# SSD scan of a hybrid encoder: decay difference and mask built in PSUM, heads in column pairs, product with C B^T on VectorE and GpSimd

## The chip, the cores and the metric

One core of one Trainium2 chip runs one launch of the whole program. The metric is device time in microseconds; the time before is the median of 3 runs, 1529.13 us (1528.3 to 1532.02).

## What is computed

Four layers over 256 tokens of width 1024. The mixers are, in order, Mamba-2 SSD, sliding-window attention, chunked attention, SSD again; each layer ends with a grouped top-2 mixture of experts. The change touches the SSD mixer alone. The reference, cut to it:

```python
z, xbc, dt_raw = split(x @ w_in)                  # z: 2048, xbc: 2048 + 2*4*128, dt: 32
xbc = silu(causal_depthwise_conv(xbc, taps=4) + conv_b)
xs, bs, cs = split(xbc)                           # 32 heads of 64; 4 groups of B, C with 128 states
dt = softplus(dt_raw + dt_bias); a = -exp(a_log)
acs = cumsum(dt * a)                              # per head
xdt = xs * dt
y = scan(...)                                     # y[l] = sum_{s<=l} (C_l . B_s) exp(acs_l - acs_s) xdt_s
y = (y + xs * d_skip) * silu(z)
y = y * rsqrt(mean(y*y over each of 4 groups) + eps) * norm_w
return y @ w_out
```

The kernel doesn't carry a state from chunk to chunk. It forms the whole causal 256 x 256 matrix of a head at once: rows are the source tokens s (two blocks of 128), columns the target tokens l. The first block has 256 columns, the second only the last 128 (those before are all masked), so that one head is one tile of 128 partitions x 384 columns (`SC`).

## The kernel before

All engines run hand-written instruction streams joined by semaphores; nothing is scheduled by a planner. Each queue is in program order. In an SSD layer (`ssd(L)` exists once for each engine):

*Projections.* 20 units of 1 MB of weights come in through SyncE's DMA queue into a ring. Each unit is two tiles of 128 x 1024. ScalarE rounds a tile to float32r (`tile_hi`, line 784), VectorE subtracts for the remainder (`tile_lo`, line 1032), TensorE multiplies three combinations (`project_in`, line 407). Units 0 to 11 give B, C and x before the convolution, units 12 to 19 give z. In between stand `dt`, its running sum (lines 449 to 454: into `ps[5]` with tokens on partitions, into `ps[6]` with heads on partitions; VectorE copies the first to `dts[:, 7]` and the second, split in two float32r parts, to `acT`, 64 partitions x 384) and the four products C B^T (into `ps[4]` to `ps[7]`), which VectorE multiplies with the triangular mask `triu` into `cbm`.

*Transposes.* After the last projection TensorE transposes x after the convolution, eight groups of four 128 x 128 (line 477), and VectorE multiplies each group with dt into `xdt` (line 1161). Group q + 4 uses the PSUM bank of group q.

*Scan.* For each of the 32 heads, in a pipeline over three PSUM banks and three buffers (`HB`):
- TensorE, `bc(h)` (line 487): one product of `pick` (a column of the identity, broadcast) with `acT` puts acs_l on all partitions;
- VectorE (lines 1193 and 1195): subtracts acs_s and takes the minimum with 0, into `seg`, in two instructions;
- ScalarE (line 846): exponential, into `dec`;
- GpSimd (line 1420): `dec` times `cbm` of the group, into `mm_`;
- TensorE, `yh(h)` (lines 500 and 501): two float32 products with `xdt`, 64 columns of weights each, into one half of the partitions of a bank that four heads share.

`bc(h+3)` is issued ahead of `yh(h)`. Every four heads VectorE gates two column tiles (`gating`, lines 1169 and 1171: the skip term and silu(z)), ScalarE squares them (`square`, line 871), and every eight heads TensorE sums the squares of a group over partitions (`sumsq`, line 511), all in the same queues as the heads. Behind the last head stand the gating of columns 14 and 15, the reciprocal root of group 0 (`group_root`, line 1180), four `group_norm` (line 1184), and the output projection (`project_out`, line 423), which needs all four banks back and the first normalised tiles. ScalarE's loads of its function table stand before the first exponential and before the first root (line 864).

## Time and profile before

| | before |
|---|---|
| median of 3 runs | 1529.13 us |
| profiled execution | 1527.99 us, of which the span 1526.2 |
| mean granted TensorE clock | 0.869 |
| PE busy | 1334.3 us |
| DVE busy | 668.8 us |
| ACT busy | 507.7 us |
| POOL busy | 82.4 us |
| line 1420 (product with C B^T, GpSimd) | 64 x 996 ns |
| line 1032 (remainder of a weight tile, VectorE) | 154 x 1224 ns |

PE is TensorE's matrix products, PEld its loads of weights, DVE VectorE, ACT ScalarE, POOL GpSimd. The times come from one profiled execution; the granted clock is given as a share of 2.4 GHz. In the page's 40 slices the scans lie in slices 4 to 6 and 33 to 35.

### The profile page before, as it was taken

The numbers are of one execution on the slowest core, as the hardware profiler recorded it, in microseconds if no ns is written. First come the engines' busy times: TensorE is split into PE (matmuls) and PEld (weight loads), VectorE is DVE, ScalarE is ACT, GpSimd is POOL, SyncE is SP. The second block draws the span as 40 slices with busy tenths as digits, with TensorE's granted clock in tenths as the row PEclk, the third lists the DMA queues.
The fourth block names the chain that finished last, engine by engine and source line by source line (L and its number), as shares of the span: only waits on it lengthen the run. The fifth ranks groups of instructions, "written<-read, shape, count | busy, mean of one in ns | idle before, by whom it ended". The sixth has DMA issues, their size and how long they took to land.

```text
span 1526.2 us, 18231 instructions
## 1 busy us (share of the span) xinstructions
PE 1334.3 (87%) x7008; PEld 920.3 (60%) x7008; DVE 668.8 (44%) x1385; ACT 507.7 (33%) x910; POOL 82.4 (5%) x110
## 2 busy tenths in 40 slices
PE   6999879699968886999598887999799989879995
PEld 6998457544457454544497455544499955655542
DVE  3985657511154436111441435211479556663113
ACT  3554334222134332211242332221355433432221
POOL 1000520000010000000000000000000025000000
PEclk8999789699978567999799567899899978978998
DMA  7445003689922017699462118499435420074991
GB/s 290 167 169 191 1 1 123 263 332 424 401 83 84 0 33 298 269 418 424 101 211 94 38 50 324 191 413 425 174 129 184 167 83 1 30 301 169 409 426 70
DMA packets 48328, 303.75 MB, mean 199 GB/s; under 512 B 6850, under 2 KB 10114, under 8 KB 13170
## 3 DMA queue, kind: packets, MB, share of 16 engines
q1 hardware_dynamic: 44848, 291.00, 48.4%
q0 software_dynamic: 3104, 11.14, 2.7%
q8 instruction: 56, 0.92, 0.2%
q10 hardware_dynamic: 290, 0.44, 0.1%
q14 instruction: 30, 0.25, 0.0%
HBM read 299.94 MB, written 2.62 MB: 198 GB/s over the span
## 4 chain that ended last, share of the span: by engine, by line
PE 73%; DVE 11%; issue 9%; ACT 4%; POOL 2%; DMA 1%; DVEq 0%; POOLq 0%; ACTq 0%
PE ps L407 15%; PE ps L656 14%; PE ps L423 8%; PE ps L683 8%; PE ps L639 5%; PE ps L693 4%; PE ps L549 2%; PE ps L585 2%; PE ps L605 2%; PE ps L500 2%; PE ps L568 2%; POOL arena L1420 1%; PE ps L567 1%; DVE x L1077 1%; DVE tile_lo L1032 1%
## 5 line engine op out<-in xcount | busy, mean ns | idle before, releaser
L407 PE MATMUL ps<-xt_parts,tile_hi 128*128 128x256 f32 x1696 | 311.4, 285 | 17.5 <-DVE tile_lo L1032 17.2
L407 PEld LDWEIGHTS ps<-xt_parts,tile_hi 128*128 128x128 f32 x1696 | 267.6, 193 | 19.9 <-issue 14.8
L1032 DVE TENSOR_TENSOR tile_lo<-ring,tile_hi 128x1024 fp32r<-128x1024 f32 x154 | 188.2, 1224 | 166.4 <-ACT tile_hi L784 164.9
L784 ACT ACTIVATE tile_hi<-ring 128x1024 fp32r<-128x1024 f32 x154 | 163.0, 1063 | 236.1 <-PE ps L407 162.5
L407 PE MATMUL ps<-xt_parts,tile_lo 128*128 128x256 f32 x848 | 240.6, 284 | 0.0
L656 PE MATMUL ps<-ring,xg 128*64 128x512 f32 x1024 | 225.4, 592 | 0.0
L407 PEld LDWEIGHTS ps<-xt_parts,tile_lo 128*128 128x128 f32 x848 | 163.3, 193 | 0.0
L656 PEld LDWEIGHTS ps<-ring,xg 128*64 128x64 f32 x1024 | 73.4, 137 | 143.8 <-issue 143.7
L423 PE MATMUL ps<-tile_hi,lhs_parts 128*128 128x512 f32 x384 | 128.8, 413 | 16.7 <-issue 11.3
L1370 DVE TENSOR_TENSOR y_lo<-ps,y_hi 128x512 fp32r<-128x512 f32 x64 | 44.3, 692 | 202.8 <-ACT y_hi L980 202.8
L683 PE MATMUL ps<-ring,hT 128*64 128x512 f32 x512 | 116.9, 598 | 3.8 <-ACT hT L975 3.8
L1360 DVE SCALAR_TENSOR_TENSOR hbuf<-sil,gate_slot,ps 128x256 f32<-128x256 f32 x32 | 15.4, 481 | 195.4 <-ACT sil L968 195.4
L423 PEld LDWEIGHTS ps<-tile_hi,lhs_parts 128*128 128x128 f32 x384 | 75.6, 197 | 41.5 <-issue 20.9
L393 PE MATMUL ps<-ident,x 128*128 128x128 f32 x128 | 31.1, 426 | 66.2 <-DVE x L1077 56.7
L1420 POOL TENSOR_TENSOR arena<-arena 128x384 f32<-128x384 f32 x64 | 62.7, 996 | 341.7 <-ACT arena L846 336.3
L968 ACT ACTIVATE sil<-ps 128x256 f32<-128x256 f32 x32 | 12.3, 385 | 202.8 <-PE ps L656 202.8
L423 PE MATMUL ps<-tile_lo,lhs_parts 128*128 128x512 f32 x192 | 78.6, 410 | 0.0
L639 PE MATMUL ps<-disp,x_hi 128*128 128x256 f32 x256 | 61.5, 325 | 14.6 <-DVE disp L1338 12.7
L683 PEld LDWEIGHTS ps<-ring,hT 128*64 128x64 f32 x512 | 33.9, 136 | 63.7 <-issue 54.8
L393 PEld LDWEIGHTS ps<-ident,x 128*128 128x128 f32 x128 | 25.3, 224 | 72.0 <-DVE x L1077 62.5
L980 ACT ACTIVATE y_hi<-ps 128x512 fp32r<-128x512 f32 x64 | 38.2, 598 | 82.8 <-PE ps L683 82.8
L1128 DVE SCALAR_TENSOR_TENSOR arena<-arena,par 128x256 f32<-128x256 f32 x144 | 63.3, 481 | 1.7
(225 smaller groups left out, 1777.2 us busy)
## 6 DMA issues: line engine op xcount, KB each, us to landing
ring<-in_moe_w SPq DMA_DIRECT2D x192, 1024.0 KB, 9.4
ring<-in_ssd_w_in SPq DMA_DIRECT2D x40, 1024.0 KB, 4.9
ring<-in_ssd_w_out SPq DMA_DIRECT2D x16, 1024.0 KB, 4.8
ring<-in_ca_w_in SPq DMA_DIRECT2D x12, 1024.0 KB, 9.7
ring<-in_swa_w_in SPq DMA_DIRECT2D x6, 1024.0 KB, 11.3
ring<-in_swa_w_out SPq DMA_DIRECT2D x4, 1024.0 KB, 4.9
ring<-in_ca_w_out SPq DMA_DIRECT2D x4, 1024.0 KB, 4.8
ln_gb<-in_ln_mix_g POOLq DMA_DIRECT2D x4, 512.0 KB, 4.2
```

Source lines behind the costliest of these rows:

```text
L393: t = pe.transpose(ps[k // 2][:, c:c + P], x[:, tt, k * P:k * P + P], ident[:])
L407: t = pe.matmul(ps[pg % 4][:, c * T:c * T + T], w[:, c, k * P:k * P + P], xt_parts[:, part, k, :], start=k == 0 and m == 0, stop=k == KT - ...
L423: t = pe.matmul(ps[4 + 2 * tt + half][:, :], lhs_parts[:, ct % LB, part, tok], w[:, ct % 2, c], start=ct == 0 and n == 0, stop=ct == n_ct ...
L639: t = pe.matmul(o, src[:, tt, k * P:k * P + P], disp[:, tt, 4 * q:4 * q + 4, :].rearrange("p e c -> p (e c)"), start=m == 0 and tt == 0, s ...
L656: t = pe.matmul(ps[0][e * CAP:e * CAP + CAP, :], xg[:, (p // 2) % 2, k, c:c + CAP], w[:, (k % 4) * 512:(k % 4) * 512 + 512], start=k == 0, ...
L683: t = pe.matmul(ps[1 + half][e * CAP:e * CAP + CAP, :], hT[:, f, e * CAP:e * CAP + CAP], w[:, c:c + 512], start=f == 0, stop=f == FT - 1)
L693: t = pe.matmul(ps[4 + 2 * tt + half][:, :], sel[:, p, tt * P:tt * P + P], y[:, p % 2, half * 512:half * 512 + 512], start=False, stop=Fal ...
L784: act.activation(hi, w, ACT.Copy).then_inc(S["tile_hi"], 1)
L1032: dve.tensor_tensor(lo, w, hi.bitcast(F32), ALU.subtract).then_inc(S["tile_lo"], 1)
L1128: ins = dve.scalar_tensor_tensor(dst, src, w, dst, ALU.mult, ALU.add)
L1370: dve.tensor_tensor(y_lo[:, p % 2, c], ps[1 + half][:, :], y_hi[:, p % 2, c].bitcast(F32), ALU.subtract)\
L1420: pool.tensor_tensor(mm_[:, h % HB, :], dec[:, h % HB, :], cbm[:, h // HPG, :], ALU.mult)\
```

## The change

The difference acs_l - acs_s and the mask are now built by TensorE in PSUM, in four accumulating products per head: acs_l as before, a matrix `below` that is -1e30 where the source token is later than the target (through the identity), and twice -acs_s (`acT` as weights, a negated column of the identity, `minus`, broadcast as the moving operand). ScalarE takes the exponential straight from PSUM; `seg`, its two VectorE instructions and the running sum with tokens on partitions are gone, and `cbm` is a plain copy without the mask. The product with C B^T goes to VectorE for three heads of four and to GpSimd for the heads 1, 5, 9 and so on. `yh` takes two heads at a time and alternates between them, block by block; `bc` of two heads is issued ahead of it. The buffers `dec` and `mm_` become four. The transposes and the scalings are placed between projections 15 to 18 (`xdt` moves in the arena so that it doesn't lie over the operands of the projections, whose place `dec` and `mm_` take). Behind the scan `group_root(0)` and four norms come before the last gatings, and on ScalarE the first `lhs_high` before the last squares. The factor of the mean goes into a constant `ones_g`. Five small operations of VectorE at the start make the constants. The diff, cut:

```diff
-HB = 3
+HB = 4
@@ arena
-        seg = take(HB * SC).rearrange("p (g c) -> p g c", g=HB)
         dec = take(HB * SC).rearrange("p (g c) -> p g c", g=HB)
         mm_ = take(HB * SC).rearrange("p (g c) -> p g c", g=HB)
+        xdt = take(TT * DI, XDT_AT + 2 * KT * T).rearrange("p (a c) -> p a c", a=TT)
+        cbm = take(NG * SC).rearrange("p (g c) -> p g c", g=NG)
@@ tensor: ssd
-                pe.matmul(ps[5][:, 0:NH], triu[:, 0:P], da[:, 0, :], start=True, stop=True)
-                pe.matmul(ps[5][:, NH:2 * NH], ones[:, :], da[:, 0, :], start=True, stop=False)
-                pe.matmul(ps[5][:, NH:2 * NH], triu[:, 0:P], da[:, 1, :], start=False, stop=True)
...
                 for n in range(12, 20):
                     project_in(L, n)
-
-                pe.wait_ge(S["conv_done"], j * CT_BC + 24)
-                for q in range(8):
...
+                    if n < 15:
+                        continue
+                    if n == 15:
+                        pe.wait_ge(S["conv_done"], j * CT_BC + 24)
+                    for q in range(2 * (n - 15), min(8, 2 * (n - 15) + 2)):
...
                 def bc(h):
...
                     if h >= 3:
-                        pe.wait_ge(S["seg_sb"], 2 * (j * NH + h - 2))
-                    pe.matmul(ps[h % 3][:, 0:SC], pick[:, h:h + 1].to_broadcast([2 * NH, P]), acT[:, :],
-                              start=True, stop=True).then_inc(S["bc_ps"], 1)
+                        pe.wait_ge(S["dec_sb"], j * NH + h - 2)
+                    o = ps[h % 3][:, 0:SC]
+                    pe.matmul(o, pick[:, h:h + 1].to_broadcast([2 * NH, P]), acT[:, :], start=True, stop=False)
+                    pe.matmul(o, ident_r[:, :], below[:, :], start=False, stop=False)
+                    pe.matmul(o[:, 0:T], acT[:, 0:P], minus[:, h:h + 1].to_broadcast([2 * NH, T]), start=False, stop=False)
+                    pe.matmul(o[:, T:SC], acT[:, P:T], minus[:, h:h + 1].to_broadcast([2 * NH, P]), start=False, stop=True)\
+                        .then_inc(S["bc_ps"], 1)
                 def yh(h):
...
-                    pe.matmul(o[:, c:c + T], xdt[:, 0, h * DH:h * DH + DH], mm_[:, h % HB, 0:T], start=True, stop=False)
-                    t = pe.matmul(o[:, c + P:c + T], xdt[:, 1, h * DH:h * DH + DH], mm_[:, h % HB, T:SC],
-                                  start=False, stop=True)
-                    t.then_inc(S["y_ps"], 1)
+                    for block in range(2):
+                        for e in (h, h + 1):
+                            o = ps[b][DH * (e % 2):DH * (e % 2) + DH, c + block * P:c + T]
+                            t = pe.matmul(o, xdt[:, block, e * DH:e * DH + DH], mm_[:, e % HB, block * T:block * P + T],
+                                          start=block == 0, stop=block == 1)
+                            if block == 1:
+                                t.then_inc(S["y_ps"], 1)
...
-                for h in range(NH):
-                    if h + 3 < NH:
-                        bc(h + 3)
+                for h in range(0, NH, 2):
+                    for e in (h + 3, h + 4):
+                        if e < NH:
+                            bc(e)
                     yh(h)
@@ scalar: ssd
-                    act.activation(dec[:, h % HB, :], seg[:, h % HB, :], ACT.Exp).then_inc(S["dec_sb"], 1)
+                    act.activation(dec[:, h % HB, :], ps[h % 3][:, 0:SC], ACT.Exp).then_inc(S["dec_sb"], 1)
...
-                square(j, 7)
                 for ct in range(3):
                     lhs_high(L, sz, ct, "yn_sb", j * CT_X + ct + 1)
+                square(j, 7)
@@ vector: ssd
-                            dve.tensor_tensor(cbm[:, g, 0:T], ps[4 + g][:, 0:T], triu[:, :], ALU.mult)
-                            dve.tensor_tensor(cbm[:, g, T:SC], ps[4 + g][:, T:SC], triu[:, 0:P], ALU.mult).then_inc(S["cb_sb"], 1)
+                            dve.tensor_copy(cbm[:, g, :], ps[4 + g][:, 0:SC]).then_inc(S["cb_sb"], 1)
+                    for q in range(2 * (n - 15), min(8, 2 * (n - 15) + 2)):
+                        if q >= 0:
+                            scaled(q)
...
                 for h in range(NH):
-                    dve.tensor_scalar(seg[:, h % HB, 0:T], ps[h % 3][:, 0:T], acs[:, 0, h:h + 1], 0.0,
-                                      ALU.subtract, ALU.min).then_inc(S["seg_sb"], 1)
-                    dve.tensor_scalar(seg[:, h % HB, T:SC], ps[h % 3][:, T:SC], acs[:, 1, h:h + 1], 0.0,
-                                      ALU.subtract, ALU.min).then_inc(S["seg_sb"], 1)
+                    if h % 4 != 1:
+                        dve.wait_ge(S["dec_sb"], j * NH + h + 1)
+                        if h >= HB:
+                            dve.wait_ge(S["y_ps"], j * NH + h - HB + 1)
+                        dve.tensor_tensor(mm_[:, h % HB, :], dec[:, h % HB, :], cbm[:, h // HPG, :], ALU.mult)\
+                            .then_inc(S["m_sb"], 1)
                     if h % 4 == 1 and h >= 4:
                         gating(2 * (h // 4) - 2)
                         gating(2 * (h // 4) - 1)
...
-                gating(14)
-                gating(15)
                 group_root(0)
                 for ct in range(4):
                     group_norm(ct)
+                gating(14)
+                gating(15)
@@ gpsimd: ssd
-                for h in range(NH):
+                for h in range(1, NH, 4):
...
                     pool.tensor_tensor(mm_[:, h % HB, :], dec[:, h % HB, :], cbm[:, h // HPG, :], ALU.mult)\
-                        .then_inc(S["m_sb"], 1)
+                        .then_inc(S["m_pool"], 1)
```

## Rows read from the trace of the kernel before

**Rows 1.** The page, busy time by engine.
```profile
PE 1334.3 (87%) x7008; PEld 920.3 (60%) x7008; DVE 668.8 (44%) x1385; ACT 507.7 (33%) x910; POOL 82.4 (5%) x110
```

**Rows 2.** Stretches: both scans, transposes; length, busy by engine (count), clock, DMA share, GB/s.
```profile
150.59:211.78 61.19, 52.57 (x185) 29.00 (x184) 36.55 (x99) 22.03 (x50) 31.29 (x32) 0.80 0.02 8
1235.48:1298.28 62.80, 56.29 (x185) 30.70 (x184) 36.68 (x98) 22.06 (x50) 31.36 (x32) 0.76 0.02 7
144.97:150.59 5.62, 4.29 (x34) 3.36 (x32) 4.26 (x7) 2.83 (x3) 0.00 (x0) 1.00 0.53 190
```

**Rows 3.** Stretches inside the scans: the longest low ones, and one fall.
```profile
153.10:166.80 13.70, 12.65 (x31) 6.32 (x31) 7.00 (x20) 4.80 (x11) 6.96 (x8) 0.51 0.00 1
1238.60:1262.50 23.90, 22.84 (x56) 11.42 (x57) 11.55 (x32) 7.54 (x17) 12.95 (x14) 0.51 0.00 0
171.70:173.60 1.90, 0.70 (x3) 0.27 (x3) 1.70 (x6) 1.90 (x6) 1.49 (x2) 0.91 0.00 0
```

**Rows 4.** Timeline, TensorE, two heads' starts at the low clock.
```profile
156.22 0.69 PE L487 MATMUL ps<-acT,pick 64*128 64x384 f32 x1
...
158.31 0.69 PE L487 MATMUL ps<-acT,pick 64*128 64x384 f32 x1
```

**Rows 5.** Timeline, TensorE, one head at the full clock; one `sumsq`.
```profile
166.57 0.43 PE L487 MATMUL ps<-acT,pick 64*128 64x384 f32 x1
166.94 0.65 PE L500 MATMUL ps<-arena 128*64 128x256 f32 x2
...
167.73 0.44 PE L487 MATMUL ps<-acT,pick 64*128 64x384 f32 x1
...
190.60 1.99 PE L511 MATMUL ps<-arena,ones 128*128 128x256 f32 x8
```

**Rows 6.** Timeline, TensorE, transposes and the first three `bc`.
```profile
144.97 1.91 PE L477 MATMUL ps<-ident,arena 128*128 128x128 f32 x16
...
150.59 0.79 PE L487 MATMUL ps<-acT,pick 64*128 64x384 f32 x3
```

**Rows 7.** Groups by form, 150.59 to 211.78: busy us, mean ns, idle before, releasers.
```profile
L1420 POOL TENSOR_TENSOR arena<-arena 128x384 f32<-128x384 f32 x32 | 31.3, 996 | 172.3 <-ACT arena L846 170.0 <-PE ps L501 2.1
L846 ACT ACTIVATE arena<-arena 128x384 f32<-128x384 f32 x32 | 16.1, 517 | 39.6 <-DVE arena L1195 38.6 <-POOL arena L1420 0.6
L1193 DVE TENSOR_SCALAR arena<-ps,arena 128x256 f32<-128x256 f32 x32 | 15.3, 477 | 4.9 <-PE ps L487 4.9
L1169 DVE SCALAR_TENSOR_TENSOR arena<-arena,par,ps 128x256 f32<-128x256 f32 x15 | 7.1, 476 | 17.5 <-PE ps L501 17.5
L1171 DVE TENSOR_TENSOR arena<-arena 128x256 f32<-128x256 f32 x14 | 6.2, 441 | 0.5
```

**Rows 8.** Timeline, TensorE, sixteen float32r products of 128 columns in the expert stage.
```profile
312.62 2.01 PE L720 MATMUL ps<-ident_r,disp 128*128 128x128 f32 x16
```

**Rows 9.** Timeline, TensorE, a product with one row of weights, low clock.
```profile
18.50 0.63 PE L442 MATMUL ps<-dtb,ones 1*128 1x32 f32 x2
19.06 0.42 PE L441 MATMUL ps<-w_dt,xT 128*128 128x32 f32 x1
```

**Rows 10.** Timeline, TensorE, expert products alternating between two halves of the columns.
```profile
321.48 4.89 PE L656 MATMUL ps<-ring,xg 128*64 128x512 f32 x22
```

**Rows 11.** The page's groups: a VectorE difference of 1024 columns, a ScalarE read of PSUM.
```profile
L1032 DVE TENSOR_TENSOR tile_lo<-ring,tile_hi 128x1024 fp32r<-128x1024 f32 x154 | 188.2, 1224 | 166.4 <-ACT tile_hi L784 164.9
...
L968 ACT ACTIVATE sil<-ps 128x256 f32<-128x256 f32 x32 | 12.3, 385 | 202.8 <-PE ps L656 202.8
```

**Rows 12.** Timeline behind the last exponential of the first layer's scan.
```profile
209.77 1.28 ACT L864 ACT_TABLE_LOAD   x1
...
213.48 1.74 DVE L1180 RECIPROCAL arena<-arena 128x256 f32<-128x256 f32 x1
...
215.26 1.67 DVE L1184 SCALAR_TENSOR_TENSOR arena<-arena,par 128x256 f32<-128x256 f32 x4
...
217.37 0.76 PE L423 MATMUL ps<-tile_hi,lhs_parts 128*128 128x512 f32 x1 [5.63 <-issue]
```

More of the change, by code:

```diff
@@ L112, in trunk @@
         pick = sb("pick", [2 * NH, NH], F32R)
+        minus = sb("minus", [2 * NH, NH], F32R)
+        below = sb("below", [P, SC], F32R)
+        ones_g = sb("ones_g", [P, P])
         ones_r = sb("ones_r", [P, P], F32R)
@@ L459, in ssd @@
                 pe.wait_ge(S["conv_done"], j * CT_BC + 8)
[L460 removed]
+                pe.wait_ge(S["cum_sb"], j + 1)
                 for g in range(NG):
@@ L467, in ssd @@
                     project_in(L, n)
[L469 to L478 removed]
+                    if n < 15:
[3 more added lines that the diff above has]
+                    for q in range(2 * (n - 15), min(8, 2 * (n - 15) + 2)):
+                        tt, c4 = q % 2, q // 2
+                        if q < 4:
+                            pe.wait_ge(S["cb_sb"], NG * j + q + 1)
+                        else:
+                            pe.wait_ge(S["xdt_sb"], 8 * j + q - 3)
+                        for c in range(4):
+                            t = pe.transpose(ps[4 + q % 4][:, c * P:c * P + P], cv[:, 4 * c4 + c, tt * P:tt * P + P], ident[:])
+                        t.then_inc(S["xs_ps"], 1)
                 def bc(h):
@@ L609, in moe @@
                 if L == 0:
-                    pe.wait_ge(S["zeroed"], 6)
+                    pe.wait_ge(S["zeroed"], 11)
                 pe.wait_ge(S["rt_exp"], L + 1)
@@ L1017, in _ @@
             dve.tensor_scalar(alpha_i[:, :], ident[:, :], ALPHA, None, ALU.mult).then_inc(S["zeroed"], 1)
+            dve.tensor_scalar(ones_g[:, :], ones[:, :], float(NG) / DI, None, ALU.mult).then_inc(S["zeroed"], 1)
+            for n in range(2):
+                dve.tensor_scalar(minus[n * NH:n * NH + NH, :], ident[0:NH, 0:NH], -1.0, None, ALU.mult).then_inc(S["zeroed"], 1)
+            for lo_c, hi_c in ((0, T), (T, SC)):
+                dve.tensor_scalar(below[:, lo_c:hi_c], triu[:, 0:hi_c - lo_c], 1.0, -NEG, ALU.subtract, ALU.mult).then_inc(S["zeroed"], 1)
             dve.wait_ge(S["par_in"], 16)
@@ L1457, in _ @@
                     swa()
-                else:
+                elif KINDS[L] == CA:
                     ca()
```

63 lines of the change are left out of this document (24 added, 39 removed).

## The prediction, made before the changed kernel ran

> **What bounds the kernel now.** I read the page first: TensorE is busy 87% of the span, VectorE 44%, ScalarE 33%, GpSimd 5% [rows 1]. So TensorE sets the time wherever it is never idle, and the change can only win where it waits. The change touches the two SSD layers (the first and the fourth) and in them the scan over 32 heads, with the eight groups of transposes ahead of it and the normalisation behind it. The second view is the table of stretches: from the first `bc` to the last `yh` the scan takes 61.19 us in the first layer and 62.80 in the fourth. TensorE is busy for 52.57 and 56.29 of these, but at a mean granted clock of only 0.80 and 0.76 [rows 2]. With two levels (2.4 and 1.2 GHz) that is 24.5 us (2 x 0.20 x 61.19) and 30.1 us at the low one, per scan. Two of those stretches are 13.7 and 23.9 us long, and TensorE worked through nearly all of each [rows 3]. Ahead of the scan, 5.62 us go from the last projection to the first `bc`, in which TensorE transposes and VectorE scales, one waiting for the other [rows 2].
>
> The third view is TensorE's timeline of one head. At the low clock a head (one `bc`, two blocks of `yh`) takes 2.09 us with no wait (156.22 to 158.31); at the full clock 1.16 us (166.57 to 167.73) [rows 4, 5]. The columns are 384 for `bc` and (256+128)x4 for `yh` (a float32 product is recorded as two instructions and streams four times), 1920 in all: 1.60 us at 1.2 GHz, 0.80 at 2.4. So 0.36 to 0.49 us of a head go to something else. From `bc` to `yh` it is 0.37 - 0.16 = 0.21 us at the full clock [rows 5], and behind `yh` 0.79 - 0.64 = 0.15. Three `bc` in a row take only 0.79 us, about 0.18 each [rows 6]: the extra is paid where the shape of the tile changes, not in `bc` itself. 32 heads at 1.16 would be 37.3 us, and three `sumsq` at 1.9 each [rows 5] 5.7. With 24 us at the low clock the work alone is some 54 us; the rest, 7 to 8 us, is waiting. The by-form table of the scan says for what: VectorE's gating stands in the same queue as the two subtractions of each head and waits 17.5 us for `yh`, ScalarE then waits 38.6 us for VectorE's `seg`, and `yh` waits for GpSimd, whose product takes 1.00 us for each of the 32 heads [rows 7].
>
> **The change, part by part (one SSD layer).**
>
> *Ahead of the scan.* Three small float32 products (six records) go; at the 0.11 us spacing of 128-column weight loads [rows 8] that is 0.7 us off the stream. The 32 transposes move between the last projections. Sixteen take 1.91 us from the first start to the last end, and without the last one's own length of about 0.27 that is 0.109 us each [rows 6]: 3.5 us straight onto TensorE, which has no wait there. The VectorE scalings (0.68 us each) and the plain copies of C B^T fall into VectorE's idle time beside the projections, where a tile has 2.8 us of TensorE for 1.2 us of VectorE: nothing. If that cover were gone, it would cost the 5 us that it costs now. Behind the last projection `bc(0)` still waits for ScalarE's last tile and its SiLU, 1.9 us. So `bc(0)` comes at 144.97 - 0.7 + 3.5 + 1.9 = 149.7 instead of 150.59: -0.9 us.
>
> *`bc`.* One product of 384 columns becomes four, of 384, 384, 256 and 128. The spacing of float32r products at the full clock is 0.175 us for 384 columns [rows 6], and not under 0.115 for 256 or 128, since the weights of 128 columns take that long [rows 8]: 0.175 + 0.175 + 0.12 + 0.115 = 0.58 us. The second has 128 rows of weights, the others 64, so two changes of tile shape come in. No row shows that change. The nearest is the float32 product with one row of weights between products of 128 rows, with no wait between: from its start to the next product 0.56 us at the low clock for two records of 0.215, 0.13 us too much for the change of shape [rows 9]. The dearest neighbour is `bc` to `yh`, 0.21. I take 0.10 at the full clock and 0.12 at the low one, with 0 and 0.21 as ends. `bc` then takes 0.78 us (1.31 at the low clock: 320 + 320 + 213 + 213 ns by the columns and the weight loads, and 0.24).
>
> The Trainium skill (TensorEngine Tiling (Array Packing), Key Properties) states that changing the tiling mode drains TensorE, which speaks against mixing 64 and 128 rows of weights in one group. By that rule the end of 0.21 would apply and the layer would lose 7 us more than in my sum; the gap at `bc` to `yh` agrees with it, and the one-row product shows less.
>
> *`yh` in pairs.* Two heads write partitions 0 to 63 and 64 to 127 of one bank alternately. The expert products do exactly that: 22 records of 512 columns in 4.89 us, 0.22 each with the last one's drain counted in, where two passes over 512 columns last 0.427 [rows 10]. So two halves run side by side, and a pair of heads costs what one did, 1536 cycles: 0.64 us and 0.06 for starts, 0.70 (1.33 at the low clock). The change of shape before and behind it (0.31; 0.49 at the low clock) is paid once per pair.
>
> *One pair of heads on TensorE*: 2 x 0.78 + 0.70 + 0.31 = 2.57 us at the full clock, against 2 x 1.16 = 2.32 now; 2 x 1.31 + 1.33 + 0.49 = 4.44 at the low one, against 4.17. TensorE gets more work, not less. Sixteen pairs: 41.1 us, `sumsq` 5.7.
>
> *What no longer waits.* VectorE loses the two subtractions of each head (0.48 us for the longer) and gets three products of four. One of 256 columns takes 0.44 [rows 7] and one of 1024 takes 1.22 [rows 11], so 384 take 0.57. With the gating of two columns (about 1.8 us) that is 3.5 us per four heads, against TensorE's 5.1. ScalarE reads PSUM: 384 columns between 0.385 (256 from PSUM) [rows 11] and 0.52 (now, from SBUF) [rows 7]; with two squares at most 2.9 us per four heads. GpSimd does one product of 1.0 us in four, with `bc(h+3)` and `bc(h+4)` (1.6 us) between its start and the `yh` that wants it. So TensorE becomes the bound and the gating's waits go. What stays: ScalarE's squares of columns 4, 8 and 12 wait for `sumsq`, and the exponentials of the next heads are queued behind them: twice about 0.6 us, and 2.1 at the last one, where nothing is left to overlap: 3.3 us. The scan at the full clock: 41.1 + 5.7 + 3.3 = 50.1 us.
>
> *The clock.* TensorE is idle for 1.9 us before `bc(0)`, as it was for 1.2 us of the stretch 171.7 to 173.6, in which the clock fell [rows 3]. I expect one fall per scan and a low stretch as long as the first one now, 13.7 us. In it 1 - 2.57/4.44 = 0.42 of the time is lost: 5.8 us. The scan takes 55.9 us against 61.19 and 62.80: -5.3 and -6.9.
>
> *Behind the scan.* `group_root(0)` and four norms now stand ahead of the gating of columns 14 and 15. Now the last `yh` is followed by gating (to 213.5), reciprocal 1.74, four norms 1.67 and the first `lhs` parts, and the output projection starts at 217.37, 7.6 us behind the last exponential (209.76) [rows 12]. After it: table load and root 1.8, reciprocal 1.8, norms 1.7, gating 1.8, first `lhs_low` 0.4: 7.5 us, but the last `yh` ends sooner behind the last exponential, as 0.57 of VectorE stand where 1.0 of GpSimd stood. Counted from the last `yh` it is 6.0 against 5.6: +0.4.
>
> The new constants of VectorE (five small operations, 1 us) lie in the idle 4.5 us before the first transposed x, and the DMA queues are idle during the scan: nothing.
>
> **Sum.** First layer -0.9 - 5.3 + 0.4 = -5.8; fourth -0.9 - 6.9 + 0.4 = -7.4; together -13.2. The profiled execution took 1527.99 us (span 1526.2 and 1.8 around it), so 1514.8; the median of the runs lies 1.1 above it, so **1516**.
>
> **Rivals.**
> *The full clock throughout* (chance 0.15). The waits that precede the falls now are gone and `yh` fills both halves. Both low stretches fall away, 11.6 us: 1504. For it: at 177 to 199 the present pattern held the full clock. Against it: the idle 1.9 us before `bc(0)`, and low stretches in which TensorE was never idle [rows 3]. The Trainium skill (TensorE: Matmul & The Clock Gate, What's actually happening) has the throttled clock as the default that activity releases, which is this rival; the 23.9 us at the low clock with TensorE busy for 22.8 don't agree with it as it stands.
> *The clock as low as before* (0.22). 24.5 and 30.1 us low instead of 13.7 each: (27.2) x 0.42 = 11.4 us more, 1527, no change that can be told. More waits gone, but TensorE has 0.25 us more work per pair.
> *Slower: the changes of tile shape in `bc`* (0.20). 64 per layer. At 0.21 us each they cost 7.0 us more per layer than I count and eat the gain (1530); from there it is a loss, and at 0.3 us, with a drain and an uncovered weight load, it is 12.8 more per layer: 1541. For it: 0.21 from `bc` to `yh` [rows 5]. Against: 0.13 at the low clock at the one-row product [rows 9].
> *The pairs don't run side by side* (0.03): 16 x 0.64 = 10 us more per layer, 1536. The expert rows speak against it.
> My forecast has 0.40.
>
> **How the numbers follow.** A measurement of this kernel can tell about 0.3%, 4.6 us. Faster by more (below 1524.5) is my case, the full clock and a part of the third: 0.62. Within: 0.17. Slower: 0.21. The range runs from 1500 (full clock, changes of shape nearly free) to 1537 (most of the slower case); about 2 in 10 are left out.
>
> **What would show it.** Right: the stretch from the first `bc` to the last `yh` is 54 to 58 us, pairs of heads at 2.5 to 2.6 us at the full clock, idle TensorE inside the scan under 5 us, GpSimd no longer on the chain, 3.5 us of transposes inside the projections. The four products of one `bc` spaced over 0.78 us confirm the price of the shape; over 1.0 us and the slower rival holds. A mean granted clock of 0.88 in the scan is my case, 0.77 the third. It would be wrong altogether if `bc` waited for ScalarE in steady state, or if the 128-column product or a broadcast moving operand streamed slower than its columns.

## The result and the profile after

The change makes the kernel slower: 1546.37 us (median of 4 runs, 1545.17 to 1547.12) against 1529.18 beside it, a ratio of 1.0108 [1.0091, 1.0126]. The profiled execution took 1545.17 us, its span 1543.3. That is 30 us above the forecast of 1516 and outside its range of 1500 to 1537.

The page of the changed kernel, busy time by engine:

```profile
PE 1360.8 (88%) x7188; PEld 941.9 (61%) x7188; DVE 649.8 (42%) x1300; ACT 507.3 (33%) x910; POOL 37.3 (2%) x62
```

TensorE gained 26.5 us of busy time and 180 instructions, VectorE and GpSimd lost theirs, as the change says [rows 1]. The same kernel's stretches: both scans, the low-clock part of each, and from the last `yh` to the output projection (length, busy by engine PE, PEld, DVE, ACT, POOL with counts, clock, DMA share, GB/s):

```profile
149.67:220.03 70.36, 68.23 (x280) 40.81 (x280) 26.20 (x56) 22.51 (x49) 8.79 (x8) 0.73 0.04 15
1246.28:1317.73 71.45, 69.46 (x280) 41.41 (x280) 26.18 (x56) 22.58 (x49) 8.71 (x8) 0.71 0.04 15
152.80:190.30 37.50, 37.50 (x119) 21.97 (x119) 10.49 (x22) 7.83 (x17) 3.66 (x4) 0.50 0.05 21
1248.50:1289.40 40.90, 40.90 (x126) 23.66 (x125) 10.67 (x23) 9.15 (x21) 3.97 (x4) 0.50 0.06 24
220.03:225.88 5.85, 0.01 (x1) 0.04 (x1) 5.50 (x11) 2.86 (x8) 0.00 (x0) 0.58 0.00 0
```

Against [rows 2] the scans grew by 9.2 and 8.7 us; that is the whole difference of the spans (17.1 us) and 0.7 more. Outside the scans the time changed by -0.7 us in all, where the forecast had -1.0. TensorE is now idle for about 2 us of a scan instead of 8.6 and 6.5: it is the bound, as forecast. But it works on more, and slower: each scan runs at half the clock for 37.5 and 40.9 us in one piece, in which TensorE was never idle; before, the pieces were at most 23.9 us [rows 3].

TensorE's timeline, first parts of one pair of heads at the low clock, then one pair at the full clock (start, us, line, operands):

```profile
157.44 0.69 PE L487 MATMUL ps<-acT,pick 64*128 64x384 f32 x1
...
160.95 1.55 PE L507 MATMUL ps<-arena 128*64 128x256 f32 x8
162.43 0.69 PE L487 MATMUL ps<-acT,pick 64*128 64x384 f32 x1
...
207.68 0.44 PE L487 MATMUL ps<-acT,pick 64*128 64x384 f32 x1
208.04 0.19 PEld L488 LDWEIGHTS ps<-below,ident_r 128*128 128x128 f32 x1 [0.19 <-issue]
208.05 0.45 PE L488 MATMUL ps<-below,ident_r 128*128 128x384 f32 x1
208.42 0.37 PE L489 MATMUL ps<-minus,acT 64*128 64x256 f32 x1
208.63 0.22 PE L490 MATMUL ps<-minus,acT 64*128 64x128 f32 x1
208.69 0.39 PE L487 MATMUL ps<-acT,pick 64*128 64x384 f32 x1
...
209.74 0.87 PE L507 MATMUL ps<-arena 128*64 128x256 f32 x8
210.54 0.44 PE L487 MATMUL ps<-acT,pick 64*128 64x384 f32 x1
```

A pair takes 2.86 us at the full clock (207.68 to 210.54) and 4.99 at the low one (157.44 to 162.43); forecast were 2.57 and 4.44, and two heads of before took 2.32 and 4.18 [rows 4, 5]. One `bc` takes 1.01 us (207.68 to 208.69) instead of the 0.78 forecast. The products of `yh` are near the forecast: eight records in 0.87, the next `bc` 0.80 behind their start.

The groups by form of the first scan (busy us, mean ns, idle before, releasers):

```profile
L856 ACT ACTIVATE arena<-ps 128x384 f32<-128x384 f32 x32 | 14.9, 486 | 20.7 <-PE ps L490 20.7
L1211 DVE TENSOR_TENSOR arena<-arena 128x384 f32<-128x384 f32 x24 | 13.2, 555 | 24.4 <-ACT arena L856 18.6 <-PE ps L507 5.7
L1187 DVE SCALAR_TENSOR_TENSOR arena<-arena,par,ps 128x256 f32<-128x256 f32 x14 | 6.7, 477 | 18.7 <-PE ps L507 18.7
L1436 POOL TENSOR_TENSOR arena<-arena 128x384 f32<-128x384 f32 x8 | 8.8, 1099 | 197.3 <-ACT arena L856 197.3
```

All of them wait for TensorE in the end: ScalarE for the last product of a `bc`, the products with C B^T for ScalarE, the gating (line 1187) for `yh`. ScalarE's 38.6 us behind VectorE's `seg` [rows 7] are gone. The gating waits as long as before, 18.7 us against 17.5, but TensorE's own idle time is down to 2 us: the other engines wait for it, and no longer it for them.

### The profile page after: what moved, and what is told of

The parts are those of the page before. It is cut to its first block, busy times and chain, and to the rows that moved or that the text cites. A ratio compares the mean times of both kernels' runs of the same rounds, so it can differ in the third digit from the quotient of the medians.

```text
span 1543.3 us, 18400 instructions
## 1 busy us (share of the span) xinstructions
PE 1360.8 (88%) x7188; PEld 941.9 (61%) x7188; DVE 649.8 (42%) x1300; ACT 507.3 (33%) x910; POOL 37.3 (2%) x62
## 3 DMA queue, kind: packets, MB, share of 16 engines
HBM read 299.94 MB, written 2.62 MB: 196 GB/s over the span
## 4 chain that ended last, share of the span: by engine, by line
PE 82%; DVE 11%; ACT 4%; issue 2%; DMA 1%; DVEq 0%; POOL 0%; ACTq 0%; POOLq 0%
PE ps L407 19%; PE ps L664 14%; PE ps L423 8%; PE ps L691 7%; PE ps L647 5%; PE ps L701 4%; PE ps L557 2%; PE ps L507 2%; PE ps L593 2%; PE ps L488 2%; PE ps L613 2%; PE ps L487 2%; PE ps L576 2%; PE ps L489 2%; PE ps L575 1%
## 5 line engine op out<-in xcount | busy, mean ns | idle before, releaser
L407 PE MATMUL ps<-xt_parts,tile_hi 128*128 128x256 f32 x1696 | 314.9, 286 | 17.5 <-DVE tile_lo L1047 17.4
L647 PE MATMUL ps<-disp,x_hi 128*128 128x256 f32 x256 | 60.4, 320 | 14.7 <-DVE disp L1354 12.8
L990 ACT ACTIVATE y_hi<-ps 128x512 fp32r<-128x512 f32 x64 | 38.2, 597 | 82.8 <-PE ps L691 82.8
L647 PEld LDWEIGHTS ps<-disp,x_hi 128*128 128x128 f32 x256 | 43.3, 209 | 32.3 <-issue 16.2
## 6 DMA issues: line engine op xcount, KB each, us to landing
ring<-in_swa_w_in SPq DMA_DIRECT2D x6, 1024.0 KB, 12.3
```

The costliest lines, as they stand in the source:

```text
L407: t = pe.matmul(ps[pg % 4][:, c * T:c * T + T], w[:, c, k * P:k * P + P], xt_parts[:, part, k, :], start=k == 0 and m == 0, stop=k == KT - ...
L647: t = pe.matmul(o, src[:, tt, k * P:k * P + P], disp[:, tt, 4 * q:4 * q + 4, :].rearrange("p e c -> p (e c)"), start=m == 0 and tt == 0, s ...
L990: act.activation(y_hi[:, p % 2, half * 512:half * 512 + 512], ps[1 + half][:, :], ACT.Copy)\
```

## The experiments

Two questions: what a change between 64 and 128 rows of weights costs, and whether the rest of the loss is the clock, and from what. `Scan` means from the first `bc` to the last `yh`; `low` is its time at the low clock, `idle` what TensorE is idle in it. A table of all kernels stands at the end of this section. The kernels were measured at different times; the median of the kernel before, beside them, lay between 1528.7 and 1532.7 us, so a difference of 4 us between two of them says nothing.

**Whole rows.** `pick`, `minus` and `acT` get 128 partitions, the upper 64 zero, so that no product of `bc` has 64 rows of weights:

```diff
-        pick = sb("pick", [2 * NH, NH], F32R)
-        minus = sb("minus", [2 * NH, NH], F32R)
+        pick = sb("pick", [P, NH], F32R)
+        minus = sb("minus", [P, NH], F32R)
...
-                    pe.matmul(o, pick[:, h:h + 1].to_broadcast([2 * NH, P]), acT[:, :], start=True, stop=False)
+                    pe.matmul(o, pick[:, h:h + 1].to_broadcast([P, P]), acT[:, :], start=True, stop=False)
...
+                        for lo_c, hi_c in ((0, T), (T, SC)):
+                            dve.tensor_scalar(acT[2 * NH:P, lo_c:hi_c], triu[2 * NH:P, 0:hi_c - lo_c], 0.0, None, ALU.mult)
```

> The changed kernel, with all four products of bc on 128 rows of weights (acT, pick and minus get 64 more rows, of zeros); columns and result the same. In the changed kernel bc takes 0.97 us at the full clock, 0.36 and 0.37 of it for the two products of 384 columns, where three bc of before stood 0.18 apart. Theory 1 (the change between 64 and 128 rows of weights costs about 0.19 us each, 64 per scan): bc falls to about 0.6 us and a pair of heads from 2.86 to 2.1; with the low clock as long as now (38 us a scan) about 1527 us in all, and if the gaps were also what kept the clock low, about 1505. Rival (the products cost what they do because of their broadcast or accumulating operands): bc stays at 0.95 and the time at 1546.

Measured: 1490.97 us, 0.9731 [0.9684, 0.9778] of before and 55 us under the changed kernel. TensorE's timeline of one pair, and the stretches of both scans:

```profile
184.28 0.44 PE L487 MATMUL ps<-acT,pick 128*128 128x384 f32 x1
184.38 0.19 PEld L488 LDWEIGHTS ps<-below,ident_r 128*128 128x128 f32 x1
184.56 0.34 PE L488 MATMUL ps<-below,ident_r 128*128 128x384 f32 x1
184.74 0.27 PE L489 MATMUL ps<-minus,acT 128*128 128x256 f32 x1
184.84 0.22 PE L490 MATMUL ps<-minus,acT 128*128 128x128 f32 x1
184.90 0.39 PE L487 MATMUL ps<-acT,pick 128*128 128x384 f32 x1
...
186.37 0.44 PE L487 MATMUL ps<-acT,pick 128*128 128x384 f32 x1
```

```profile
151.26:194.83 43.57, 39.99 (x280) 32.28 (x280) 26.52 (x56) 21.61 (x49) 9.15 (x8) 1.00 0.07 25
1219.75:1263.32 43.57, 40.00 (x280) 32.30 (x280) 26.51 (x56) 21.60 (x49) 9.16 (x8) 1.00 0.07 25
```

The same 280 records stream the same columns; only the shape of the weights is the same throughout `bc`. A `bc` takes 0.62 us instead of 1.01, a pair 2.09 instead of 2.86: four changes of shape less per pair, 0.19 us each. The weight loads (PEld) show a part of it: with whole rows the weights of line 488 start to load 0.18 us ahead of their product (184.38, 184.56), behind a change only with it (208.04, 208.05). And the clock doesn't fall in either scan. Sixteen pairs give 12.3 us per scan, 25 of the 55 us; the rest is the clock.

**Half the changes.** The mask goes first in even heads and last in odd ones, so that the masks of two neighbouring `bc` stand together; products and columns are those of the changed kernel:

```diff
+                    mask_first = h % 2 == 0
+                    if mask_first:
+                        pe.matmul(o, ident_r[:, :], below[:, :], start=True, stop=False)
...
+                    if not mask_first:
+                        t = pe.matmul(o, ident_r[:, :], below[:, :], start=False, stop=True)
```

> The changed kernel with the same four products per head in another order: an even head starts with the mask product, an odd head ends with it, so that the mask product of one head stands beside that of the next and a pair of bc changes between 64 and 128 rows of weights about 2 or 3 times instead of 4. Nothing else changes, so the zero rows of e1_rows128 play no part. If it is the changes of shape: a pair of heads goes from 2.86 to about 2.5 to 2.7 us at the full clock, and from 4.99 to about 4.5 to 4.7 at the low one. If it was the number of rows in e1_rows128: no change. For the clock: if thinned-out work keeps it low, the low stretch shortens from 38 us to 15 to 30 (about 1525 in all); if not, it stays and the time is about 1537.

Measured: 1508.11 us, 0.9853 [0.9805, 0.9901]. TensorE's timeline of one pair at the low clock (start and end) and of one at the full clock, then the scans:

```profile
161.39 0.69 PE L490 MATMUL ps<-acT,pick 64*128 64x384 f32 x1
...
165.67 0.69 PE L490 MATMUL ps<-acT,pick 64*128 64x384 f32 x1
...
1256.88 0.44 PE L490 MATMUL ps<-acT,pick 64*128 64x384 f32 x1
...
1257.27 0.22 PE L492 MATMUL ps<-minus,acT 64*128 64x128 f32 x1
1257.42 0.44 PE L494 MATMUL ps<-below,ident_r 128*128 128x384 f32 x1
1257.70 0.34 PE L489 MATMUL ps<-below,ident_r 128*128 128x384 f32 x1
...
1259.30 0.44 PE L490 MATMUL ps<-acT,pick 64*128 64x384 f32 x1
```

```profile
151.43:212.15 60.72, 58.19 (x280) 40.25 (x279) 26.08 (x56) 22.11 (x49) 8.79 (x8) 0.75 0.05 18
1233.14:1280.36 47.22, 44.70 (x280) 31.73 (x279) 25.85 (x56) 21.89 (x49) 8.83 (x8) 1.00 0.07 23
```

2.42 us a pair instead of 2.86, so 0.22 us for each of the two changes that went; at the low clock 4.28 instead of 4.99, 0.35 each. The order of four products alone, no padding and no other work, gives back 38 us. Of these 14 are the changes at the full clock (32 pairs at 0.44); the rest is the clock, and that isn't the same each time. The second scan kept the full clock, the first was low for 30.7 us: in one execution the same instructions ran at either clock. Three of the four executions took 1507 to 1508 us, the fourth 1531.87, at a mean clock of 0.858 against 0.878 to 0.881.

**One product of 64 rows.** The kernel with whole rows, with `pick` alone back on 64:

```diff
-                    pe.matmul(o, pick[:, h:h + 1].to_broadcast([P, P]), acT[:, :], start=True, stop=False)
+                    pe.matmul(o, pick[0:2 * NH, h:h + 1].to_broadcast([2 * NH, P]), acT[0:2 * NH, :], start=True, stop=False)
```

> e1_rows128 with one of the four products of bc, that with pick, back on 64 rows of weights: the changes of shape per bc are as many as in the changed kernel, while three of four products keep 128 rows. If the number of changes is what costs: bc back from about 0.6 to 0.9 to 1.0 us at the full clock, a pair from 2.1 to 2.8, and the time back to 1530 or more. If the 64 rows as such cost (a product on 64 rows is slow): bc rises by a quarter of the 0.37 us that lie between the two, to about 0.7, and the time is near 1500.

Measured: 1534.29 us, 1.0023 [1.0002, 1.0044]. TensorE's timeline, the start and end of one pair at the low and of one at the full clock:

```profile
164.35 0.69 PE L487 MATMUL ps<-acT,pick 64*128 64x384 f32 x1
...
168.94 0.69 PE L487 MATMUL ps<-acT,pick 64*128 64x384 f32 x1
...
194.03 0.44 PE L487 MATMUL ps<-acT,pick 64*128 64x384 f32 x1
...
196.65 0.43 PE L487 MATMUL ps<-acT,pick 64*128 64x384 f32 x1
```

43 of the 55 us come back with one product in four, and the low clock with it (37.5 and 34.1 us). The pair has five changes instead of six and takes 2.62 us at the full clock, between 2.42 with four and 2.86 with six, and 4.59 at the low one against 4.99.

**The pairs taken apart.** The changed kernel, with the loops over the two heads and over the two blocks swapped, so that both products of one head stand together:

```diff
-                    for block in range(2):
-                        for e in (h, h + 1):
+                    for e in (h, h + 1):
+                        for block in range(2):
```

> The changed kernel, with the two heads of a yh one after the other instead of alternating by block. If the pairs run side by side in the changed kernel, a pair of heads goes from 2.86 to 3.5 us at the full clock and from 5.0 to 6.3 at the low one: 10 to 20 us per scan, 1566 to 1586 in all. If alternating gave nothing: 1546. If it is the density of work that brings the full clock back, the low stretches change in length too; the theory that only the order of the gaps matters says they stay near 38 and 41 us.

Measured: 1545.86 us, 1.0102 [1.0066, 1.0137], the time of the changed kernel. TensorE's timeline shows why:

```profile
209.34 0.88 PE L507 MATMUL ps<-arena 128*64 128x256 f32 x8
210.15 0.44 PE L487 MATMUL ps<-acT,pick 64*128 64x384 f32 x1
```

Eight records in 0.88 us, as when the order alternates (0.87). The two halves of the columns run side by side in either order. In the kernel before a `bc` stood between two heads and each had its 0.79 us alone [rows 5]; here, with no other product between them, both together take 0.81 (209.34 to 210.15). So this did not undo what it was meant to, and says nothing of what the pairs are worth.

**The pairs alone.** The kernel before, with `yh` two heads at a time and four buffers; `bc`, the subtractions and GpSimd's product stay:

```diff
-HB = 3
+HB = 4
...
-                for h in range(NH):
-                    if h + 3 < NH:
-                        bc(h + 3)
+                for h in range(0, NH, 2):
+                    for e in (h + 3, h + 4):
+                        if e < NH:
+                            bc(e)
                     yh(h)
```

> The kernel before, with one part of the change alone: yh for two heads at a time, alternating by block (and four buffers). TensorE has 0.8 us less work per pair of heads, so the queue of VectorE and GpSimd (about 1.5 us a head) becomes the bound. Theory 1 (the loss lies in bc): the scan falls from 61 us to 50 to 55, about 1512 in all. Rival (pairs thin out TensorE's work and so lengthen the low clock): low stretches over 30 us per scan and about 1525 or more.

Measured: 1530.25 us, 1.0009 [0.9989, 1.0028]. Its scans as stretches, then one of its groups by form in the first one:

```profile
152.18:215.71 63.53, 48.40 (x185) 26.53 (x184) 36.07 (x98) 21.89 (x50) 31.20 (x32) 0.60 0.02 7
1241.29:1302.44 61.15, 43.51 (x185) 24.02 (x184) 36.49 (x98) 22.12 (x50) 31.21 (x32) 0.69 0.02 8
```

```profile
L501 PE MATMUL ps<-arena 128*64 128x256 f32 x64 | 17.0, 628 | 12.6 <-POOL arena L1422 12.6
```

TensorE is busy for 48.4 and 43.5 us, though at a clock of 0.60 and 0.69, instead of 52.6 and 56.3 at 0.80 and 0.76 [rows 2]: the pairs do take work off. It turns into idle time (15 and 18 us; in the first scan 12.6 of it behind GpSimd, whose 32 products stand unchanged), and the clock is lower than before. While VectorE, ScalarE and GpSimd hand over one head at a time, the saving on TensorE is worth nothing here; how much of it the waits took and how much the clock, these runs don't separate.

**Whole rows in the kernel before**, with one head at a time and with pairs (the padding of the first experiment, for `pick` and `acT`):

> The kernel before with 128 rows of weights in bc (64 of them zeros), nothing else. If the gaps of 0.21 and 0.15 us around bc come from its 64 rows: a head goes from 1.16 to about 1.0 us at the full clock; but at the full clock the queue of VectorE and GpSimd sets the pace, so most of a gain would come from shorter low stretches (24 and 30 us of 61 and 63): with them gone, scan 55 to 57 us, about 1518. If the gaps are those of 64 columns of weights in yh: no change, 1529.

> b1_pairs_alone (the kernel before with yh for two heads at a time) with 128 rows of weights in bc, as in b2_rows128. b1_pairs_alone had 15 and 18 us of idle TensorE and 51 and 38 us at the low clock per scan, and gained nothing; b2_rows128 had 14 and 10 us at the low clock. If the pairs' gain was lost to the clock, and whole rows hold it: low stretches under 20 us, scan 50 to 54 us, about 1512. If TensorE's idle time alone makes the clock fall, whatever the rows: low stretches of 30 us and more, scan 58 us or more, 1522 or more.

Measured: 1520.98 us, 0.993 [0.991, 0.995], and 1525.83, 0.9961 [0.9941, 0.9981]. Whole rows alone give 0.7%. TensorE's timeline of one head:

```profile
170.48 0.44 PE L487 MATMUL ps<-acT,pick 128*128 128x384 f32 x1
170.85 0.65 PE L500 MATMUL ps<-arena 128*64 128x256 f32 x2
...
171.65 0.44 PE L487 MATMUL ps<-acT,pick 128*128 128x384 f32 x1
```

At the full clock nothing has changed: 0.37 us from `bc` to `yh` as with 64 rows, and 1.17 a head against 1.16 [rows 5]. A step from 128 to 64 columns of weights costs as much as one that changes the rows too, and the padding takes no change away here. Yet the time at the low clock falls to 13.7 and 10.2 us, from 23.9 and 30.7. So the clock doesn't go by the number of changes alone: with that number and their price the same, whole rows kept it up for longer. With pairs on top TensorE is idle for 19 to 21 us and low for 28 to 32: slightly worse.

**More columns.** The changed kernel with the mask product issued twice (twice -1e30 is masked all the same; TensorE gets 384 columns more in each `bc`, with no change of shape more):

```diff
                     pe.matmul(o, ident_r[:, :], below[:, :], start=False, stop=False)
+                    pe.matmul(o, ident_r[:, :], below[:, :], start=False, stop=False)
```

> The changed kernel, with the mask product of bc issued twice (-2e30 instead of -1e30, the same result): 384 columns more per head on 128 rows, without a further change of shape. By its columns 0.17 us per head at the full clock and 0.32 at the low one. Clock as before the edit: 7 to 8 us more per scan, about 1561. If denser work brings the full clock back earlier (a low stretch of 20 us instead of 38): up to 7 us back per scan, about 1548.

Measured: 1561.22 us, 1.0162 [1.0082, 1.0243]; scans of 78.69 and 78.64 us, low for 44.4 us each. More streaming between the same changes did not lift the clock there. Three of its four executions took 1561 to 1562 us, but one took 1541.85, at a mean clock of 0.873 instead of 0.865; that one was not the profiled one, so where its clock was higher isn't known.

**acs_s as ScalarE's bias.** The two products with `minus` go; the running sum with tokens on partitions comes back and is the bias of the exponential, which is then two instructions:

```diff
-                    pe.matmul(o[:, 0:T], acT[:, 0:P], minus[:, h:h + 1].to_broadcast([2 * NH, T]), start=False, stop=False)
-                    pe.matmul(o[:, T:SC], acT[:, P:T], minus[:, h:h + 1].to_broadcast([2 * NH, P]), start=False, stop=True)\
-                        .then_inc(S["bc_ps"], 1)
...
+                    act.activation(dec[:, h % HB, 0:T], ps[h % 3][:, 0:T], ACT.Exp, bias=dts[:, 7, h:h + 1])
+                    act.activation(dec[:, h % HB, T:SC], ps[h % 3][:, T:SC], ACT.Exp, bias=dts[:, 7, NH + h:NH + h + 1])\
```

> The changed kernel, with -acs_s as the bias of ScalarE's exponential (two instructions a head, one for each block, and the three small products for the running sum with tokens on partitions are back) instead of the last two products of bc. bc has two products and still two changes of shape per head. Theory of the shape: 0.2 us of columns per head go, the changes stay: bc about 0.77 us, a pair about 2.4 at the full clock, of which nearly a half is gaps. If thin work keeps the clock low, the low stretches are as long as the changed kernel's or longer (45 us and more per scan) and the time is 1530 to 1546; if the clock doesn't depend on it, 16 x 0.4 us per scan at the full clock and more at the low one go: about 1528.

Together with whole rows and the mask over its 256 non-zero columns only:

> A candidate: 128 rows of weights as in e1_rows128, the bias as in e4_bias, and the mask product only over the 256 columns in which the mask isn't zero. bc takes about 0.37 us at the full clock (0.175 + 0.115 and a change towards yh), a pair of heads 1.7 on TensorE, so VectorE (3.5 us per four heads) and ScalarE (3.7) become the bound. If the clock holds: scan 38 to 41 us, about 1484 in all. If TensorE's work gets too thin to hold the full clock (rival, as in b1_pairs_alone): low stretches come back and it isn't faster than e1_rows128, 1490 to 1510.

Measured: 1529.97 us, 1.0001 [0.9979, 1.0023], and 1495.98, 0.9775 [0.9738, 0.9812]. The first still changes shape in every `bc` and is low for 30.7 us of each scan. The second has no change left in `bc`, but TensorE is idle for 11 us, 7.0 of them waiting for an exponential (ScalarE is busy for 28.7 us in 82 instructions against 21.6 in 49), and low for over 7, and it falls behind the four-product version with whole rows.

**No idle time before the scan.** The changed kernel, with sixteen products into a bank that is overwritten later, in the gap before `bc(0)`:

```diff
                     if h == 0:
+                        pe.wait_ge(S["xdt_sb"], 8 * j + 5)
+                        for k in range(16):
+                            pe.matmul(ps[4][:, 0:T], ident_r[:, :], xt_parts[:, 0, k % KT, :], start=True, stop=True)
                         pe.wait_ge(S["proj_free"], pg0 + 20)
```

> The changed kernel with sixteen products without use (128 x 128 weights, 256 columns, 1.9 us) in the idle time of TensorE between the last projection and the first bc. The prediction put one fall of the clock per scan down to that idle time. If so: no fall at the start of the scan, the low stretches of 38 and 41 us go or start later, up to 16 us back per scan (1515 to 1530). If the scan's own work makes the clock fall: it falls a few us after the first bc as before, 1546.

Measured: 1513.88 us, 0.9922 [0.9885, 0.9959]. Its executions come at two times, 1512 to 1514 us and 1524 to 1529; the profiled one is of the second kind and shows in its stretches what sets them apart:

```profile
151.20:220.14 68.94, 66.80 (x281) 39.98 (x280) 26.06 (x56) 22.34 (x49) 8.79 (x8) 0.75 0.05 16
1246.67:1300.87 54.20, 52.06 (x281) 32.20 (x280) 25.98 (x56) 22.12 (x49) 8.82 (x8) 1.00 0.06 20
```

In the first scan the clock fell at 156.5 us all the same, 5.3 us behind `bc(0)`, though TensorE had had no idle time since the projections; the second ran at the full clock and is the changed kernel's scan at that clock, 54.20 us. The difference of the two is 14.7 us, and the profiled execution's 1528.4 less 14.7 is 1513.7, the lower time, which six of the ten executions took, at a mean clock of 0.887 to 0.890 against 0.872 to 0.875: there, it seems, neither scan falls. The changed kernel itself had no such execution among its four. So the idle time has a hand in the fall, but is neither needed for it nor, as whole rows show (1.69 us idle before `bc(0)`, no fall), enough.

**The version to keep.** Whole rows, the mask product over the 256 columns in which `below` is not zero, and `sumsq` two heads earlier:

```diff
-                    pe.matmul(o, ident_r[:, :], below[:, :], start=False, stop=False)
+                    pe.matmul(o.rearrange("p (a c) -> p a c", a=3)[:, 0::2, :], ident_r[:, :],
+                              below[:, :].rearrange("p (a c) -> p a c", a=3)[:, 0::2, :], start=False, stop=False)
...
-                    if h % 8 == 4 and h >= 8:
+                    if h % 8 == 2 and h >= 8:
```

> A candidate on top of e1_rows128: the mask product only over the 256 columns where the mask isn't zero (0.053 us per head, 1.7 us per scan), and sumsq two heads earlier, so that the squares of the next group don't wait for it with the exponentials behind them (0.7 us twice and 2.1 us at the last head, about 3 per scan). TensorE bound at the full clock: scan 39 us instead of 43.6, about 1482. If the thinner work lets the clock fall: 1490 or more.

Measured: 1481.66 us, 0.9679 [0.9648, 0.971], the fastest here: 50 us under the kernel before beside it (1531.73). Its first scan as a stretch:

```profile
150.23:189.62 39.39, 37.91 (x280) 30.39 (x280) 26.52 (x56) 21.86 (x49) 8.32 (x8) 1.00 0.08 28
```

**All kernels.** Changes are those of the shape of the weights per pair of heads (two of them are round `yh`, four in before, where `yh` comes head by head); both scans, us:

| kernel | us | changes | scan | low | idle |
|---|---|---|---|---|---|
| before | 1529.2 | 4 | 61.2, 62.8 | 23.9, 30.7 | 8.6, 6.5 |
| changed | 1546.4 | 6 | 70.4, 71.5 | 37.5, 41.0 | 2.1, 2.0 |
| pairs taken apart | 1545.9 | 6 | 70.4, 70.4 | 37.5, 37.5 | 2.1, 2.1 |
| mask twice | 1561.2 | 6 | 78.7, 78.6 | 44.4, 44.4 | 1.8, 1.8 |
| no idle before | 1513.9 | 6 | 69.0, 54.2 | 34.1, 0 | 2.1, 2.1 |
| one of 64 rows | 1534.3 | 5 | 66.7, 65.2 | 37.5, 34.1 | 2.4, 2.5 |
| bias | 1530.0 | 5 | 60.0, 60.3 | 30.7, 30.7 | 4.3, 4.3 |
| half the changes | 1508.1 | 4 | 60.7, 47.2 | 30.7, 0 | 2.5, 2.5 |
| whole rows | 1491.0 | 2 | 43.6, 43.6 | 0, 0 | 3.6, 3.6 |
| bias, whole rows | 1496.0 | 2 | 47.4, 47.3 | 7.6, 7.2 | 11.0, 10.9 |
| best | 1481.7 | 2 | 39.4, 39.4 | 0, 0 | 1.5, 1.5 |
| before, whole rows | 1521.0 | 4 | 59.1, 56.5 | 13.7, 10.2 | 9.9, 8.9 |
| before, pairs | 1530.3 | 2 | 63.5, 61.2 | 51.2, 38.2 | 15.1, 17.6 |
| before, pairs, whole rows | 1525.8 | 2 | 60.5, 60.7 | 31.7, 28.1 | 18.9, 20.6 |

## Why the prediction was wrong

**The start: right.** `bc(0)` stands at 149.67; 149.7 was forecast. The transposes lie inside the projections. That it is right to 0.03 us is luck: the idle time before `bc(0)` was 1.69 us and not 1.9, and in the runs that leave the work before the scan as it is, or pad it with a few small VectorE operations, `bc(0)` stands between 150.2 and 152.1.

**The price of a change of shape: the step that failed first.** I took 0.10 us at the full clock and 0.12 at the low one, from a product with one row of weights [rows 9]; 0.19 to 0.24 and 0.35 to 0.40 were measured (whole rows, half the changes, one product of 64 rows). Why the one-row product paid only 0.13 no run shows. Product by product a change costs in two places: the last product ahead of it is followed 0.09 us later (0.15 from `minus` to the mask, 1257.27 to 1257.42, against 0.06 from `minus` to `pick` without a change, 184.84 to 184.90), and the first one behind it is followed 0.10 later (0.28 behind the first mask, 1257.42 to 1257.70, against 0.18 with whole rows, 184.56 to 184.74). The neighbour in the scan itself, 0.21 from `bc` to `yh` [rows 5], was the right one, and I had put it down as the far end. The Trainium skill (TensorEngine Tiling (Array Packing), Key Properties) says that a change of tiling mode drains TensorE; whole rows and half the changes agree, with 0.39 us less per `bc` and 0.44 less per pair. The scan at the full clock is 54.2 us and not 50.1, 4.1 us per scan: sixteen pairs at 0.29 us more are 4.6, and the waits were smaller than my 3.3.

**The diagnostic for it: right.** "Over 1.0 us and the slower rival holds": 1.01, and it holds. But at 0.21 us a change that rival was to give 1530, and it priced the full clock only. The rival of the low clock was to give 1527. Each is a half of what came, and the prediction weighed them only one at a time: both together would have given 1516 + 14 + 11.4 = 1541.

**The clock: the step that cost most.** "One fall per scan and a low stretch as long as the first one now, 13.7 us": there is one fall per scan, but the low stretches are 37.5 and 41.0 us, a mean clock of 0.73 and 0.71 in the scans, where 0.88 was the sign of this forecast. At 2.86 against 4.99 us a pair, 0.43 of each is lost, 16.0 and 17.5 us where 5.8 was forecast. In sum: 2 x 4.1 for the shapes and (70.4 - 54.2 - 5.8) + (71.5 - 54.2 - 5.8) = 21.9 for the clock make 30.1 us; 1546.4 - 1516 is 30.4.

Its reason failed too, as the whole of it. I put the fall down to the idle time before `bc(0)`. Whole rows have that idle time and no fall; the filled gap had a fall in one scan of its profiled execution, though most of its executions seem to have had none. The table shows four things: the two kernels with two changes a pair and at most 3.6 us idle (whole rows, best) were at the full clock throughout; of the changed kernel's own products, six changes a pair went with 37.5 and 41.0 us low, four with 30.7 and 0, two with none, the idle time before the scan being the same; in the kernel before, with one head at a time, whole rows leave the changes as they are and the low time falls from 24 and 31 us to 14 and 10; and few changes alone are not enough, since the two pairs kernels of before, with two changes but 15 to 21 us idle, were low for 28 to 51 us. TensorE was busy by the profile for all of the 37.50 us at 0.50, so being busy alone did not bring the full clock back. The rival of the full clock throughout leaned on the rule of the Trainium skill (TensorE: Matmul & The Clock Gate, What's actually happening) that activity releases the throttled clock; that stretch does not agree with it if activity means busy time by the profile. (The prediction says of the low stretches before that TensorE was never idle in them; it was busy for 12.65 of 13.70 and 22.84 of 23.90 us [rows 3].) Which property of the work holds the clock down stays open. At the full clock the changed kernel would take about 1514 us with all its changes of shape, and without them it takes 1491: of the 55 us between 1546 and 1491 the changes cost 22 to 25 us in themselves and some 30 by way of the clock.

**`yh` in pairs: right in its price, and by another cause than I named.** 0.80 us to the next `bc`, where 0.70 and about a half of 0.31 were forecast. The alternation does nothing (pairs taken apart); that no `bc` stands between two heads does it.

**What no longer waits: right.** VectorE's product takes 555 ns (0.57 forecast), ScalarE's exponential 486 (0.385 to 0.52), GpSimd's 1099 (1.0); TensorE is the bound with 2 us idle. What these waits are worth shows with whole rows: with the waits (before, pairs, whole rows) a scan takes 60.5 us and TensorE is idle for 19, without them (whole rows) 43.6 and 3.6, though TensorE has more columns. Part of that is the clock, 0.74 against 1.00.

**The tail: right.** ScalarE's and VectorE's timeline behind the last exponential of the changed kernel:

```profile
218.53 1.28 ACT L874 ACT_TABLE_LOAD   x1
...
220.27 1.75 DVE L1198 RECIPROCAL arena<-arena 128x256 f32<-128x256 f32 x1 [0.83 <-ACT arena L874]
...
222.06 1.67 DVE L1202 SCALAR_TENSOR_TENSOR arena<-arena,par 128x256 f32<-128x256 f32 x4
...
225.88 0.77 PE L423 MATMUL ps<-tile_hi,lhs_parts 128*128 128x512 f32 x1 [5.85 <-DVE arena L1189]
```

The output projection starts 7.35 us behind the last exponential (7.5 forecast) and 5.85 behind the last `yh` (6.0).

## What to carry to other kernels

Count the changes of the weights' shape in a TensorE stream, and price one by the nearest change in the same loop; padding the operands with zero rows to one shape, or ordering the products so that equal shapes stand together, cost nothing that shows here and gave back 55 and 38 us, more than half of it by way of the clock. When work is moved onto TensorE, forecast the scan at both levels of the clock: a stream that is busy throughout by the profile can still be held at the low one, and that was the larger part of this loss. An engine's saving may count only once the hand-over before it is faster too: the pairs alone gave nothing. And take more than a few executions of such a kernel: with the same instructions the clock fell in some scans and not in others, 14 us apart.

## What was not expected of the hardware

- A change between 64 and 128 rows of weights costs 0.19 to 0.24 us at the full clock and 0.35 to 0.40 at the low one. Rows of zeros cost no time: in the kernel before, `yh` follows the `pick` product after 0.37 us with 64 rows (166.57 to 166.94) and with 128, half of them zeros (170.48 to 170.85).
- Products into the two halves of the columns overlap also when one half's stand wholly ahead of the other's in the queue: 0.88 us against 0.87.
- The clock fell within a scan in which TensorE had been busy since the projections before it (156.5 us, no idle time before `bc(0)`), and stayed low for 34 us with TensorE busy; with the same instructions it stayed up 1100 us later.
- With the changes of shape and their price the same, whole rows in the kernel before cut the time at the low clock from 23.9 and 30.7 us to 13.7 and 10.2.
